# Scaling the carried state's output on ScalarE instead of VectorE in a bidirectional SSD scan

**Trace summary.** The page is one execution under the profiler, slowest core; times in us unless marked ns, Lnnn a source line. Parts: engine busy times, 40 slices in busy tenths (PEclk is TensorE's granted clock), DMA queues, the critical chain, the costliest instruction groups (busy, mean ns, idle before and its releaser), DMA issues.

```text
span 3144.8 us, 36788 instructions
## 1 busy us (share of the span) xinstructions
PE 2638.5 (84%) x13179; PEld 1798.9 (57%) x13179; DVE 2051.1 (65%) x2372; ACT 1364.1 (43%) x2090; POOL 462.4 (15%) x478
## 2 busy tenths in 40 slices
PE   4999997897858999999996779888894978888773
PEld 3778785666746777777774668765572322222221
DVE  2999997876457998999995799997753211111112
ACT  5221434435647787787884522426352211121111
POOL 0220005530024010000001110025300000000001
PEclk8999999998969999999998899989996999999997
DMA  7764210025567999999997323110347999999996
GB/s 259 240 223 169 66 41 27 14 94 201 192 249 280 384 376 380 377 381 381 376 375 247 102 74 90 47 41 14 122 173 309 398 404 402 401 402 404 403 405 236
DMA packets 257917, 766.99 MB, mean 244 GB/s; under 512 B 19118, under 2 KB 107246, under 8 KB 257806
## 3 DMA queue, kind: packets, MB, share of 16 engines
q1 hardware_dynamic: 232231, 691.61, 58.1%
q0 software_dynamic: 18880, 68.30, 7.0%
q10 hardware_dynamic: 6695, 5.60, 0.5%
HBM read 727.66 MB, written 37.78 MB: 243 GB/s over the span
## 4 chain that ended last, share of the span: by engine, by line
PE 49%; DVE 23%; DMA 11%; SPq 8%; ACT 4%; issue 2%; POOL 0%; DVEq 0%; ACTq 0%; POOLq 0%
PE PS L993 24%; DVE cacc L1720 10%; SPq L659 7%; PE PS L952 6%; PE PS L755 6%; DMA wraw<-in_exp_w_gate 5%; DMA wraw<-in_exp_w_down 4%; PE PS L1040 3%; DVE acc L1672 2%; PE PS L775 2%; PE PS L684 2%; DVE wlow L1688 2%; PE PS L936 1%; SPq L650 1%; PE PS L830 1%
## 5 line engine op out<-in xcount | busy, mean ns | idle before, releaser
L1942 DVE TENSOR_TENSOR wlo<-wr,whi 128x1408 fp32r<-128x1408 f32 (+1 forms) x427 | 593.7, 1456 | 52.6 <-ACT whi L1455 52.6
L1455 ACT CAST whi<-wr 128x1408 fp32r<-128x1408 f32 (+1 forms) x432 | 508.1, 1242 | 43.1 <-PE PS L993 37.7
L1720 DVE SCALAR_TENSOR_TENSOR cacc<-vT,par,cacc 128x783 f32<-128x783 f32 (+1 forms) x464 | 429.2, 925 | 14.2
L1040 PE MATMUL PS<-wraw,selF 128*64 128x512 f32 (+1 forms) x1536 | 346.9, 596 | 94.5 <-DMA wraw<-in_exp_w_up 60.3
L755 PE MATMUL PS<-uhi,whigh 128*128 128x512 f32 (+1 forms) x896 | 319.8, 357 | 42.2 <-DVE wlow L1688 42.1
L755 PE MATMUL PS<-uhi,wlow 128*128 128x512 f32 (+1 forms) x896 | 314.4, 351 | 0.0
L755 PE MATMUL PS<-ulo,whigh 128*128 128x512 f32 (+1 forms) x896 | 314.3, 351 | 0.0
L1040 PEld LDWEIGHTS PS<-wraw,selF 128*64 128x64 f32 x1536 | 108.6, 143 | 324.1 <-issue 197.1
L2016 DVE TENSOR_TENSOR gB<-PS,gB 64x1408 f32<-64x1408 f32 x16 | 25.9, 1616 | 367.8 <-ACT gB L1526 367.8
L2260 POOL TENSOR_TENSOR eps<-masks 128x1 f32<-128x1 f32 x64 | 41.1, 642 | 1359.6 <-DVE idg L1936 979.2
L755 PEld LDWEIGHTS PS<-uhi,whigh 128*128 128x128 f32 x896 | 173.9, 194 | 81.0 <-issue 37.4
(11 more groups left out here) (297 smaller groups left out, 4652.1 us busy)
## 6 DMA issues: line engine op xcount, KB each, us to landing
wr<-in_exp_w_gate SPq DMA_DIRECT2D x128, 704.0 KB, 7.3
wr<-in_exp_w_up SPq DMA_DIRECT2D x128, 704.0 KB, 7.5
wr<-in_exp_w_down SPq DMA_DIRECT2D x176, 512.0 KB, 5.5
wraw<-in_exp_w_gate SPq DMA_DIRECT2D x64, 1408.0 KB, 24.2
wraw<-in_exp_w_up SPq DMA_DIRECT2D x64, 1408.0 KB, 24.5
wraw<-in_exp_w_down SPq DMA_DIRECT2D x80, 1024.0 KB, 21.0
aslot<-in_ada_w SPq DMA_DIRECT2D x44, 1024.0 KB, 8.2
whalf<-in_w_in SPq DMA_DIRECT2D x80, 512.0 KB, 4.0
```

The source lines that it names most:

```text
L1040: m = pe.matmul(dst(kk, b, w), x_[kk], wraw[:, slot + kk, f:f + w], start=first, stop=last[kk])
L1455: act.copy(whi[:, slot, 0:width], wr[:, slot, 0:width]).then_inc(S("hi_made"), 1)
L1720: chain(STT(a, vT[:, j, v0 + k + 1:v0 + k + 1 + vw], tap(k + 1), a, ALU.mult, ALU.add))
L1942: TT(wlo[:, slot, 0:width], wr[:, slot, 0:width], whi[:, slot, 0:width].bitcast(F32), ALU.subtract).then_inc(S("lo_made"), 1)
```

**Timings so far.**

- median of 3 runs: 3146.18 us (3145.55 to 3148.52)
- the profiled execution's own time: 3146.51 us
- span of its profile: 3144.8 us
- TensorE busy: 2638.5 us (84%)
- VectorE busy: 2051.1 us (65%)
- ScalarE busy: 1364.1 us (43%)
- GpSimd busy: 462.4 us (15%)
- scan of layer 0: about 530 to 677 us of the span
- scan of layer 1: about 2130 to 2242 us of the span

**Task.**

```python
def ssd_chunked(x, dt, a, bm, cm, h0):
    ...
    h_prev, h_final = _ssd_inter_chunk(xdt, bc, cum, h0)
    ...
    scores = jnp.einsum('bclgn,bcsgn->bcgls', cc, bc)
    y_diag = jnp.einsum('bcgrls,bcsgrp->bclgrp', scores[:, :, :, None] * decay, xdt)
    y_off = jnp.einsum('bclgn,bcgrpn,bclgr->bclgrp', cc, h_prev, jnp.exp(cum))
    return (y_diag + y_off).reshape(x.shape), h_final
```

**Modification.** ScalarE scales the read state's output: sixteen multiplications of 64 columns, each from PSUM into `otmp` with one factor for each row. They stand in its program behind the `xdt` pieces of the same step. VectorE waits for them (`o_taken`) and adds `otmp` to `Y` as before. The second read and those behind it first wait on ScalarE for a count of `yd_taken` that VectorE reaches after it has added the previous `otmp`.

```diff
@@ ScalarE @@
                 scale_x(0, [(0, 0, H), (1, 0, H)]).then_inc(S("xdt_ready"), 1)
+                reads_done, read_at = 0, 0
                 for q, (ch, g) in enumerate((ch, g) for ch in main for g in range(G)):
...
                         if g == G - 1:
                             ins.then_inc(S("xdt_ready"), 1)
+                    for d, n, at_ in steps_at(main, q):
+                        if (d, n, at_) in reads(main):
+                            act.wait_ge(*W("o_ready", reads_done + 1))
+                            if reads_done:
+                                act.wait_ge(*W("yd_taken", read_at + 1))
+                            for h in range(H):
+                                f = d * 96 + at_ * H + h
+                                ins = act.mul(otmp[:, h * HD:(h + 1) * HD],
+                                              PS[:, 4 + h // 8, (h % 8) * HD:(h % 8 + 1) * HD], dts[:, EC, f:f + 1])
+                            ins.then_inc(S("o_taken"), 1)
+                            reads_done, read_at = reads_done + 1, q
                     if q == KD:
                         for k in range(KD):
                             finish_v(k)
@@ VectorE @@
-                    ov = otmp[:].rearrange("p (h n) -> p h n", h=H)
                     if (d, n, ch) in reads(main):
-                        dve.wait_ge(*W("o_ready", done["read"] + 1))
-                        seen(TT(ov, PS[:, 4:6, :].rearrange("p b (h n) -> p (b h) n", n=HD), per_head(EC, d * 96 + ch * H),
-                                ALU.mult), "o_taken", done["read"] + 1)
+                        dve.wait_ge(*W("o_taken", done["read"] + 1))
                         done["read"] += 1
                         chain(TT(Y[:, ch, :], Y[:, ch, :], otmp[:], ALU.add))
```

**Predicted.** The prediction took one dependent chain through the engines to bound the two scans. Reads at 34 us plus ScalarE's order at 10 us made 44 us more, forecast as 3189 us, between 3167 and 3207.

**After the run.** Change in run time: +1.5%.

| | before | after |
|---|---|---|
| median | 3146.59 us (4 runs, 3145.55 to 3148.52) | 3194.74 us (4 runs, 3193.80 to 3195.69) |
| the profiled execution's span | 3144.8 us | 3192.8 us |
| VectorE busy | 2051.1 us | 2012.6 us |
| ScalarE busy | 1364.1 us | 1424.1 us |
| layer 0: first read to the output projection's first matmul | 556.79 to 676.88: 120.1 us | 554.59 to 694.57: 140.0 us |

The change costs 48.15 us: ratio 1.0152, 95% interval 1.0136 to 1.0167. The output projection begins 17.7 us later than before in layer 0 and 46.5 us later in layer 1, and the whole span grows by 48.0 us. So the loss arises in the two scans, and what comes behind them gives nothing back.

The account below looks back on a forecast made before the run.

Parts of the forecast that it names:

- the chain: In the two scans, one dependent chain from engine to engine, 12.6 us between state reads in layer 0's steady part.
- The 44 us: Whole predicted loss from the two scans: 34 us for the reads plus 10 us for ScalarE's order.
- 2.7 us more for each of 18 reads.: At each read, sixteen ScalarE multiplications take 3.9 us in place of VectorE's 1.24 us: 48 us in all.
- I take back 0.8 us on average.: Per read, the later state decay may escape GpSimd, though the addition to Y may meet dAm; 0.8 us returns.
- my sum: Net growth per read in the scans: 2.7 us more less 0.8 us back leaves 1.9 us, 34 us in all.
- The SiLUs: 7 us in layer 1, 3 us in layer 0.: ScalarE's order: the next exponential, and layer 1's SiLUs, stand behind the read; 7 us there, 3 us in layer 0.
- The sum passes on.: After the scans: nothing later can start before a scan ends, so all 44 us reach the total time.
- The rival: Every update's decay escapes GpSimd, 1.6 us each, and later weight streams swallow the rest: about 3148 us; within 0.2%, chance 0.03.

**Why the prediction was right.**

The forecast was 3189 us, from 3167 to 3207, and slower with a chance of 0.95. Measured were 3194.74 us, 48 us more than the kernel before. The direction and the chain were right; the total came out closer than its parts, and that was in part luck, as shown below. The 44 us, added to the 3146.18 us known then, make 3190 us, 1 us more than the forecast.

**The main cause.** Sixteen 64-column multiplications on ScalarE take 3.39 us where VectorE's single one took 1.22 us, and they stand on a chain on which every engine waits for the one before it, 18 times in the kernel. With one ScalarE copy of the same 1024 columns (1.01 us, the scaling left out) at the same place the kernel took 3155.14 us: 39.6 of the 48 us go with this length. With the eight SiLUs of layer 1 also put ahead of the read it took 3147.06 us against 3146.88 us before, so with these two gone nothing of the loss is left. The second part is ScalarE's order: the next exponential, and in layer 1 the SiLUs, now stand behind the read. The two causes don't simply add up: the order alone, with VectorE multiplying as before and ScalarE only waiting at this place, cost 13.9 us, and with the long read kept but the exponential put ahead of it 9.1 us came back.

**"2.7 us more for each of 18 reads."** Right in kind, too high in size. I took 3.9 us for the sixteen multiplications from as many like ones out of SBUF (3.93 us in the trace of before). From PSUM they took 3.39 us, so 2.17 us more each, 39 us instead of 48.

**"I take back 0.8 us on average."** This was for the decay of the state, which would start too late to meet GpSimd's `xw`. For VectorE's own work it was right: the decay's median went from 2.43 to 1.23 us, the addition to Y mostly took 1.26 us, and both together took 16.4 us less, 0.9 us for each read. But what I summed was VectorE's chain, and another one took over: behind the read now stands the exponential, behind it TensorE's scores and outputs of two steps, without a gap. The steady distance of reads in layer 0 grew by 0.86 us (12.62 to 13.48), where my sum had 1.9 us. When the exponential was put ahead of the read, this distance didn't shrink but rose to 15.0 us on average: the decay then met GpSimd's `dAm` (1.95 us), and in three of the five intervals TensorE's clock fell (0.72 in one stretch of 5 us). I had foreseen neither.

**The last pair of reads.** This the prediction missed, having priced all reads alike. The last two reads of a layer came 15.4 us apart instead of 8.4 us, 14 us in all, where the sum had 3.8. They have no state update behind them, so no decay gives anything back, and TensorE, idle for 4.06 us until the exponential behind the read is done, comes back at half clock. With the exponential ahead of the read the pair of layer 0 was 10.56 us apart: some 2.2 of its 7.0 us are the length, and 4.8 us the exponential's place with the slow matmuls that follow from it. I had named this wait, but priced it only together with the SiLUs, at 10 us. So the term per read was too large where the chain runs steadily and too small at the ends, and by luck the two misses cancelled: without the pairs around the SiLUs the two scans grew by 33 us, where 16 reads at 1.9 us make 30.

**"The SiLUs: 7 us in layer 1, 3 us in layer 0."** Right in sum, too low in layer 1 and too high in layer 0. In layer 1 the pair of reads around them moved apart by 10.95 us, against 8.9 us forecast with the regular 1.9 us; in layer 0, where no read stands at their step, the corresponding pair moved by 2.55 us against 4.9 us. Putting the SiLUs ahead of the read gave 12.0 us back in the timed runs, but only 6.9 us of them show at the spot. A wait of ScalarE alone, with VectorE multiplying as before, cost 13.9 us; its trace has 9.0 us at this spot.

**"The sum passes on."** Right: 46.5 us behind at the end of the second scan, 48.0 us at the end. The rival, that decays and later weight streams would swallow it (3148 us), found nothing: the decays did mostly escape GpSimd, 12.7 us in all, and the time still grew.

**What to carry to other kernels.**

Moving work to an idle engine pays only if the work is off the chain; price it by how long the next instruction waits, not by the busy time that it frees (here 38.5 us of VectorE were freed and 48 us lost). When one wide multiplication with a broadcast factor becomes many narrow ones with a factor each, the instruction count is the price: 18 reads of sixteen instructions cost 39.6 us more than 18 of one copy. Then look at what stands behind the new wait in that engine's program order (here eight SiLUs and the next exponential), and price the first and last rounds of a loop by themselves, as they lack the work that hides it.

**What the runs showed of the hardware.**

- ScalarE's narrow multiplications. Sixteen of 64 columns from PSUM span 3.39 us and eight of 128 columns 2.18 us, with 361 and 382 ns for one. One thus follows the other after (3.39 - 0.36)/15 = 0.20 us and (2.18 - 0.38)/7 = 0.26 us, which makes some 0.15 us for an instruction and 0.86 ns for a column, an estimate from these two. From SBUF sixteen of 64 columns span 3.93 us, a step of 0.24 us. The Trainium skill, "ScalarE: Activation LUTs", section "What ACT_TABLE_LOAD costs", gives about 280 ns plus 0.833 ns a column with one pointer operand and an overlap of about 93 ns; that is a step of 0.24 us at 64 columns, an estimate from the page. The SBUF trace agrees; from PSUM the step was shorter, 0.20 us.
- VectorE and GpSimd. A VectorE operation with two SBUF inputs that starts while GpSimd's `xw` runs ends about 1.1 us behind its end, as if it began only then (with eight multiplications per read 606.00 to 608.47, with `xw` from 605.50 to 607.40; alone it takes 1.22 us). The Trainium skill, "SBUF — State Buffer", section "SBUF: two separate sides", says that the two share a port pair as an exclusive lock and that the loser "fully blocks". The trace agrees, and in both directions: in the steady part of the changed kernel `dAm`'s two instructions take 2.04 us where M starts only during the second of them, and 3.02 us where M, 1.60 us long then instead of 1.22, falls between them. The additions of the state from PSUM never stretched (1220 to 1222 ns in all 16). VectorE can lose to several GpSimd operations in a row: in the kernel before, the addition to Y that began at 571.84 took 7.97 us, while GpSimd went without a gap through `dAm` (from 570.83), `xw` (574.82) and `dAm` again (576.68).
- TensorE's clock. After a wait of 4.06 us at the end of layer 0 the granted clock was 0.79 over 18 us, a mix of the two levels, and two score matmuls took 2.04 us, where after a wait of 2.33 us in the steady part they took 1.10 us. In the kernel before, without that wait, the clock over the same reads was 1.00. A late operand can cost more than its lateness.
